# Two blocks on one core: each group's squares within its group, and the last group's steps in another order

**Profiler page.** How to read it: one execution, slowest core, us unless ns; L and a number is a source line. 1 busy time by engine, 2 the same in 40 slices (tenths; PEclk the granted TensorE clock), 3 DMA queues, 4 the chain that set the end, 5 groups by cost and what they waited for, 6 DMA issues and landing times.

```text
span 1983.7 us, 20839 instructions
## 1 busy us (share of the span) xinstructions
PE 1800.5 (91%) x8339; PEld 1055.0 (53%) x8339; DVE 704.7 (36%) x1327; ACT 555.4 (28%) x909; POOL 19.8 (1%) x50
## 2 busy tenths in 40 slices
PE   8878789999899998678999998989888889999888
PEld 7767678888787886557762322223232223332222
DVE  0366236650469999862122111111111111111111
ACT  1142312220253433254013332222232222232222
POOL 3000000000000000000000000000000000000000
PEclk9889899999999999899999999989999989899998
DMA  4220024444343433213866999999999999999995
GB/s 166 106 86 1 31 104 159 151 151 149 125 156 141 177 109 130 85 46 125 339 244 269 428 427 428 428 427 427 428 427 428 427 428 427 427 427 427 427 427 241
DMA packets 43789, 523.28 MB, mean 264 GB/s; under 512 B 4856, under 2 KB 5048, under 8 KB 5944
## 3 DMA queue, kind: packets, MB, share of 16 engines
q1 hardware_dynamic: 42336, 511.23, 63.0%
q10 hardware_dynamic: 1368, 10.85, 1.5%
HBM read 520.95 MB, written 1.12 MB: 263 GB/s over the span
## 4 chain that ended last, share of the span: by engine, by line
PE 80%; DVE 10%; issue 5%; ACT 3%; DVEq 2%; ACTq 0%; DMA 0%
PE psum L1001 24%; PE psum L976 12%; PE psum L506 11%; PE psum L764 10%; PE psum L739 4%; PE psum L849 3%; PE psum L984 3%; DVE arena L1755 3%; PE psum L721 2%; PE psum L940 1%; DVE arena L1743 1%; PE psum L540 1%; PE psum L531 1%; DVEq L1757 1%; PE psum L965 1%
## 5 line engine op out<-in xcount | busy, mean ns | idle before, releaser
L1001 PE MATMUL psum<-arena 128*34 128x512 f32 x2048 | 480.2, 622 | 76.6 <-issue 76.0
L1001 PEld LDWEIGHTS psum<-arena 128*34 128x34 f32 x2048 | 143.7, 116 | 387.3 <-issue 386.6
L764 PE MATMUL psum<-arena 128*128 128x272 f32 x1408 | 330.5, 395 | 8.6 <-DVE arena L1928 6.9
L764 PEld LDWEIGHTS psum<-arena 128*128 128x128 f32 x1408 | 267.8, 191 | 66.7 <-DVE arena L1928 7.3
L1455 DVE SCALAR_TENSOR_TENSOR arena<-psum,arena 34x512 f32<-34x512 f32 x64 | 43.8, 684 | 708.6 <-ACT arena L1072 708.6
L506 PE MATMUL psum<-arena 128*128 128x256 f32 x1120 | 247.7, 384 | 4.8 <-DVE arena L1470 3.8
L976 PE MATMUL psum<-arena 128*34 128x512 f32 x1024 | 248.1, 641 | 0.5 <-ACT arena L1429 0.5
L506 PEld LDWEIGHTS psum<-arena 128*128 128x128 f32 x1120 | 215.0, 192 | 37.0 <-issue 6.5
L976 PEld LDWEIGHTS psum<-arena 128*34 128x34 f32 x1024 | 61.8, 119 | 173.4 <-issue 171.9
L1418 ACT ACTIVATE arena<-psum 34x512 f32<-34x512 f32 x64 | 38.1, 596 | 360.3 <-PE psum L1001 360.3
L1755 DVE SCALAR_TENSOR_TENSOR arena<-arena 128x272 f32<-128x272 f32 x240 | 105.3, 498 | 4.4
(11 more groups left out here) (378 smaller groups left out, 1448.7 us busy)
## 6 DMA issues: line engine op xcount, KB each, us to landing
arena<-in_experts SPq DMA_DIRECT2D x192, 2048.0 KB, 34.1
arena<-in_panels SPq DMA_DIRECT2D x91, 1024.0 KB, 4.9
arena<-in_down_panels SPq DMA_DIRECT2D x8, 1408.0 KB, 6.1
arena<-scr ACTq DMA_DIRECT2D x4, 2176.0 KB, 9.5
out<-arena SPq DMA_DIRECT2D x2, 512.0 KB, 2.7
arena<-in_x_cols SPq DMA_DIRECT2D x1, 544.0 KB, 4.7
arena<-in_x_cols ACTq DMA_DIRECT2D x1, 544.0 KB, 5.0
arena<-in_w_norm_final ACTq DMA_DIRECT2D x1, 512.0 KB, 6.5
```

The costliest lines, as they stand in the source:

```text
L764: ins = mm(pair[k][:, b, 0:T], slot8[k][:, c, b * P:(b + 1) * P], src[:, c, :], start=c == 0, stop=c == DC - 1)
L1001: ins = mm(psum[64 * x:64 * x + CAP, p % 2, :], xg[:, c, :], r_up[t % RING][:, c, :], start=c == 0, stop=c == DC - 1)
```

**Timings so far.**

| what | us |
|---|---|
| median of 3 runs | 1986.23 (1985.75 to 1988.6) |
| the profiled execution | 1985.39 |
| its span | 1983.7 |
| TensorE busy in it | 1800.5 (91%) |
| VectorE busy | 704.7 (36%) |
| ScalarE busy | 555.4 (28%) |
| idle of TensorE before L764 (panels), most of it for L1928 | 8.6, of that 6.9 |
| idle of TensorE before L1001 (experts) | 76.6 |

**Reference program.**

```python
proj = rms_norm_2(h, w_norm_mix) @ w_in                # conf_a, conf_g, z, xbc, dt, gates
c = conf_a * sigmoid(conf_g)
c = depthwise_conv(c, w_conf_dw, b_conf_dw)            # 31 taps, 1024 channels
c = silu(layer_norm(c, conf_ln_g, conf_ln_b))
branch_conf = c @ w_conf_out
xbc = silu(depthwise_conv(xbc, w_ssm_conv, b_ssm_conv))   # 7 taps
xs, Bs, Cs = split(xbc)
y = bidir_ssd(xs, dt, dt_bias, a_log, Bs, Cs, d_skip)  # two scans, 4 groups of 8 heads
y = rms_norm_2(y * silu(z), w_ssm_norm)                # over all 2048 channels
branch_ssm = y @ w_ssm_out
merged = gates[..., :D] * branch_conf + gates[..., D:] * branch_ssm
h = h + merged @ w_out
h = h + expert_choice_ffn(rms_norm_2(h, w_norm_ffn), w_router, w_gate, w_up, w_down)  # 16 experts
```

**Modification.** The gate panel 4 goes from `MID_B[2]` to `MID_A[3]`. ScalarE squares a group right after that group's gating, no longer in the next group, and TensorE sums these squares ahead of the next group's second panel. The 62, 89 and 89 taps of groups 0, 1 and 2 stay as many and are dealt out at six places of a group instead of four; the signal that the convolution is done comes after the gating of group 2. The last group is written out by itself: TensorE does one panel before the mean's sum, `G[2]` takes both sums of the layer norm, and the turned copy of the first 16 tokens, the products and the scan's outputs come after them. The layer norm's gain, before eight operations of VectorE with the scale, is now in ScalarE's bias step, and VectorE multiplies by the scale in one operation.

```diff
-         _run("gate", 5, 7)]
+         _run("gate", 4, 7)]
...
-         _run("z", 5, 8) + _run("gate", 4, 5),
+         _run("z", 5, 8),
...
-TAPS = [(0, 14, 12, 36), (8, 20, 12, 49), (8, 20, 12, 49)]
+TAPS = [(0, 0, 14, 12, 14, 22), (16, 6, 16, 12, 16, 23), (16, 6, 16, 12, 16, 23)]
...
 # TensorE
-            for g in range(SG):
-                if g == 3:
-                    pe.wait_ge(ev("conf_conv"), after["conf_conv"] + 1)
-                    pe.wait_ge(ev("y_read"), after["y_read"] + 4 * g)
-                    sum_parts(G[2], cc, DC, T).then_inc(ev("mean_done"), 1)
+            for g in range(3):
                 turn_x(g)
                 mid_panels(MID_A[g][0:1])
-                if g == 3:
+                turn_x0(g)
+                if g:
                     ssm_sum(g - 1)
-                    pe.wait_ge(ev("mean_read"), after["mean_read"] + 1)
-                turn_x0(g)
-                if g < 3:
-                    mid_panels(MID_A[g][1:2])
-                    if g:
-                        ssm_sum(g - 1)
+                mid_panels(MID_A[g][1:2])
                 ssm_cb(g)
-                if g == 3:
-                    mid_panels(MID_A[g][1:2])
-                    pe.wait_ge(ev("sq_ready"), SQ["conf"] + 1)
-                    pe.wait_ge(ev("ssum_read"), after["ssum_read"] + 3)
-                    sum_parts(G[3], conf_t, DC, T).then_inc(ev("sum_ready"), 1)
-                    pe.wait_ge(ev("rs_ready"), 6)
                 mid_panels(MID_A[g][2:])
                 ssm_y(g)
                 mid_panels(MID_B[g])
+
+            turn_x(3)
+            mid_panels(MID_A[3][0:1])
+            pe.wait_ge(ev("conf_conv"), after["conf_conv"] + 1)
+            sum_parts(G[2], cc, DC, T).then_inc(ev("mean_done"), 1)
+            ssm_sum(2)
+            mid_panels(MID_A[3][1:2])
+            pe.wait_ge(ev("sq_ready"), SQ["conf"] + 1)
+            sum_parts(G[2], conf_t, DC, T).then_inc(ev("sum_ready"), 1)
+            mid_panels(MID_A[3][2:3])
+            pe.wait_ge(ev("rs_ready"), 6)
+            turn_x0(3)
+            ssm_cb(3)
+            mid_panels(MID_B[3][0:1])
+            ssm_y(3)
+            mid_panels(MID_B[3][1:])
...
 # ScalarE, groups 0 to 2 (cross_decays: cross_forward and cross_backward in one)
-                cross_forward(g)
                 copy_mid(MID_A[g][0:1])
-                cross_backward(g)
+                cross_decays(g)
                 own_decays(g)
...
-                if g:
-                    squares(g - 1)
                 copy_mid(MID_A[g][1:2])
...
-                    copy_mid(MID_B[g][1:3])
+                copy_mid(MID_B[g][1:2])
                 arg_exp(zt, "z", g + 1, "z_exp")
-                    copy_mid(MID_B[g][3:])
+                copy_mid(MID_B[g][2:4])
+                squares(g)
+                copy_mid(MID_B[g][4:])
...
 # ScalarE, group 3
+            first_rows(3)
+            copy_mid(MID_A[3][0:1])
+            act.wait_ge(ev("centred"), after["centred"] + 1)
+            A(conf_t, cc, ACT.Square).then_inc(ev("sq_ready"), 1)
+            cross_decays(3)
+            copy_mid(MID_A[3][1:2])
+            own_decays(3)
+            norm_scale(6, G[2], T)
+            z_ln(3)
+            copy_mid(MID_A[3][2:3])
+            act.wait_ge(ev("conf_scaled"), 1)
+            for c in range(DC):
+                A(cc[:, c, :], cc[:, c, :], ACT.Identity, scale=pcol("ln_g", c), bias=pcol("ln_b", c))
+            act.drain()
+            sigmoid_ln(conf_t, cc, "conf")
+            copy_mid(MID_B[3][0:1])
+            arg_exp(zt_last, "z", 4, "z_exp")
+            arg_exp(conf_t, "conf", 1, "csig_ready")
...
 # VectorE
                 ssm_x(g, 1)
-                if g == 3:
-                    centre()
                 ssm_e(g)
-                if g == 3:
-                    add_sum(g - 1)
+                conf_taps(TAPS[g][0])
                 ssm_x(g, 2)
                 if g < 2:
                     sigmoid_arg(glu_t, glu(g)[:, :, 1, :], "glu", g + 1)
-                if g < 3:
-                    conf_taps(TAPS[g][0])
+                conf_taps(TAPS[g][1])
...
                 ssm_out(g)
-                conf_taps(TAPS[g][1])
+                conf_taps(TAPS[g][2])
                 sigmoid_arg(six, gq[(g + 1) % 2], "group", g + 2)
-                conf_taps(TAPS[g][2])
+                conf_taps(TAPS[g][3])
                 silu(g + 1)
                 sigmoid_arg(zt, zT[:, 4 * g:4 * g + 4, :], "z", g + 1)
-                conf_taps(TAPS[g][3])
-                if g == 2:
-                    assert taps_done[0] == 240
-                    dve.nop().then_inc(ev("conf_conv"), 1)
+                conf_taps(TAPS[g][4])
                 z_silu(g, zt)
                 gated(g)
-
+                conf_taps(TAPS[g][5])
+
+            assert taps_done[0] == 240
+            dve.nop().then_inc(ev("conf_conv"), 1)
+            ssm_x(3, 0)
+            ssm_x(3, 1)
+            centre()
+            ssm_e(3)
+            add_sum(2)
             dve.wait_ge(ev("rs_ready"), 6)
-            dve.drain()
-            normed(lambda c: cc[:, c, :], lambda c: cc[:, c, :], "ln_g", T).then_inc(ev("conf_scaled"), 1)
+            TT(cc, cc, rs[:, 0:T].unsqueeze(1).to_broadcast([P, DC, T]), MUL).then_inc(ev("conf_scaled"), 1)
+            ssm_x(3, 2)
+            ssm_cbm(3)
+            dve.drain()
+            ssm_m(3)
             sigmoid_arg(zt_last, zT[:, 12:16, :], "z", 4)
             ssm_out(3)
             z_silu(3, zt_last)
```

More of the change, by code:

```diff
@@ L92 @@
              "conf_ready": ("bd_ready", 2), "conv6": ("conv_ready", 1), "csig_ready": ("expG_read", 1),
[L93 to L111, removed]
+             "diff_ready": ("scores_read", 2), "dt_copied": ("gate_w", 1), "dt_done": ("ba_done", 1),
+             "dt_exp": ("exps_ready", 2), "dt_ln": ("ez_ready", 1), "dt_neg": ("heads_copied", 2),
@@ new lines @@
+             "dt_w": ("kb_ready", 2), "dta_ready": ("mixed_ready", 1), "e_ready": ("Y_done", 14),
+             "esig_ready": ("gate_exp", 1), "ex_out": ("gexp_read", 1), "g6_ready": ("g6_ready", 0),
+             "gathered": ("dec_done", 2), "glu_exp": ("rn_ln", 4), "gsig_ready": ("o_copied", 2),
+             "h_ready": ("qk_ready", 1), "hacc_turned": ("expG_done", 1),
+             "htok_copied": ("probsT_copied", 6), "lgT_copied": ("probs_ready", 2),
+             "lgT_done": ("res_ready", 4), "lg_done": ("heads_done", 2), "lg_exp": ("raw1_ready", 1),
@@ new lines @@
+             "lg_shifted": ("shifted", 2), "ln_ready": ("silu_ready", 2), "m_ready": ("BT_ready", 14),
+             "mean_done": ("kk_done", 2), "mean_read": ("vn1_ready", 1), "merged_ready": ("vtok_ready", 2),
+             "oh_ready": ("oh_ready", 0), "oh_turned": ("kq_done", 2), "pads_ready": ("ffn_pad", 1),
+             "parts_squared": ("LT_ready", 2), "pos_turned": ("o_done", 2), "rfin_ready": ("rn_ready", 1),
+             "row_exp": ("ro_ln", 2), "rows_ready": ("st1_done", 1), "rst_ready": ("gsum_done", 1),
@@ new lines @@
+             "scattered": ("scattered", 0), "sig6": ("ro_ready", 1), "ss_ready": ("q_ready", 1),
+             "ssum_done": ("probsT_done", 6), "ssum_read": ("gate_w", 1), "tap_ready": ("tok_copied", 4),
+             "w0_ready": ("st1_copied", 1), "w_done": ("dec_read", 2), "x0_ready": ("Y_copied", 14),
+             "x_ready": ("PT_done", 14), "xg_ready": ("u_copied", 2), "xg_turned": ("rhs_ready", 1),
+             "xt_copied": ("XT_ready", 14), "xt_done": ("ro_sum", 2), "y_done": ("scores_done", 2),
@@ L114, in two_blocks @@
+             "y_read": ("ex12_ready", 2), "ysq_ready": ("aT_ready", 2), "z_exp": ("gate_ln", 1)}
 def two_blocks(nc, a, out):
@@ L1263, in first_rows, with cross_decays @@
                   gq[g % 2][:, 0:5, 0:META].unsqueeze(2).to_broadcast([P, 5, 8, META]), ACT.Copy).then_inc(ev("x0_ready"), 1)
-            def cross_forward(g):
+            def cross_decays(g):
                 act.wait_ge(ev("rbc_loaded"), 16 * (g + 1))
@@ L1268, in cross_forward @@
                     A(m_f1[:, h, P:2 * P], rbc[:, 0, h, META + P:T], ACT.Exp, bias=nct[:, 0, 8 * g + h:8 * g + h + 1])
-            def cross_backward(g):
                 for h in range(8):
@@ L1294, in squares @@
                 ins.then_inc(ev("yn_ready"), 1)
+            L1, L2 = slice(META, META + P), slice(META + P, T)
             A(rep16[0:META, :, :], ident[0:META, 0:META].unsqueeze(1).to_broadcast([META, 8, META]), ACT.Copy)
@@ L1330, in _ @@
                     sigmoid_ln(glu_t, glu_gate(g), "glu")
-                cross_forward(g)
-                if g == 3:
-                    act.wait_ge(ev("centred"), after["centred"] + 1)
-                    A(conf_t, cc, ACT.Square).then_inc(ev("sq_ready"), 1)
                 copy_mid(MID_A[g][0:1])
-                cross_backward(g)
+                cross_decays(g)
                 own_decays(g)
@@ L1339, in _ @@
                     arg_exp(glu_t, "glu", g + 1, "glu_exp")
+                copy_mid(MID_A[g][1:2])
+                if g < 2:
```

(42 more changed lines are left out.)

**Estimate beforehand.** VectorE's taps were taken to hold the last tap at about 833 us; the terms behind it put the output near 893 us instead of 897.66, 4.6 us sooner, with experts following: 1981.7 us, range 1977.5 to 1986.0.

**After the run.** About level: a run takes 0.21% less time than it did.

The change took the kernel from 1985.53 to 1981.54 us (medians of 20 runs each, ratio 0.9979, 95% interval 0.9970 to 0.9989). In a second comparison it took 1980.26 us against 1984.13 (12 and 17 runs, ratio 0.9987, interval 0.9974 to 1.0). So some 4 us are won by the medians; by the second ratio, whose interval reaches 1.0, it is 2.6 us. Single executions lie further apart than that: 1974.67 to 1986.01 us with the change.

A forecast was written before the change was run, and what follows sets the result against it.

The forecast's parts named there:

- VectorE paces the first three groups: From 595 to 898 us, VectorE is the late engine: 240 convolution taps at 0.455 us each, not made fewer.
- the removed wait in group 2: TensorE's 6.24 us wait for squares returns as about 8 us at the third product, with 16 taps before its scaling.
- the last tap would stay at about 833 us: End of the convolution on VectorE: signalled behind more gating but with fewer waits, so still at about 833 us.
- The sum behind it: On VectorE, 2 x 1.29 us of gating about cancels about 4 us saved on waits less 1 us lost in group 0.
- TensorE's wait of 15.05 us for the last tap: TensorE idle before the layer norm's mean sum until the convolution's last tap is done; most of 15.05 us stays.
- The stretch from the last tap to the output panels: Sums, panels, scan and layer norm from 833 us; output starts near 893 us instead of 897.66, 4.6 us sooner.
- the last group's scan outputs: Between the decay products and the last group's output and gating; put at 9.6 us.
- low clock behind a longer wait: With the third scaling's delay, it could push the last tap 5 us later, time 1988; chance of slower 0.08.
- turning the first samples, their scaling and three products: In the last group, between the panel after the second sum and the decay products; put at 4 us.
- The wait of about 10 us before the output panels: TensorE's wait before the first output panel, 6.86 us before the change, grows to about 10 us.
- The experts simply start sooner: Behind the output, experts stay paced by loads at 427 GB/s from a full ring and only start sooner.
- the earlier of the two removed waits: TensorE's 6.24 us wait before the sum of a group's squares, to be removed by squaring behind the group's own gating.

The follow-up runs named there:

- two halves: Against the kernel before: groups 0 to 2 of the change with the old last group, 1978.23 us; the changed last group with groups 0 to 2 as before, 1978.72 us.
- the kernel with the last group alone: Kernel before plus gate panel 4's move and the changed last group, group 2's squares at its head ahead of its decays: 1978.72 us, ratio 0.9968.

**Why the prediction was right, and what it left open.**

The main cause is one step of ScalarE. Before, the squares of group 2 stood in its program behind the last group's own decays. These decays wait for differences that VectorE takes only behind the centring, which needs the layer norm's mean. The gated product was ready at 836.2 us; the decays were let go at 851.49 us, and the squares began at 853.62 us, right behind them. TensorE waited 6.87 us for the squares. With this step alone taken ahead of the decays the kernel took 1978.40 us against 1984.98; with the first three groups changed, but for this step, and the last group as before, it took 1984.07 us, and the wait was 6.87 us again. In the profiles the step alone is worth 3.85 us at the first expert; where the rest of the 6.58 us between the medians comes from stays open. The squares did not pass the decays, though they were ready 17 us sooner. The Trainium skill's page "TensorE: Matmul & The Clock Gate", section "Architectural detail: the array is 16× 32×32, not 1× 128×128", calls the queues of ScalarE and VectorE strictly first in, first out. The trace agrees, 853.62 us against 836.2.

The forecast, point by point:

- The time: 1981.7 us was forecast, 1981.54 measured, a gain of 4.0 us where 4.5 was said.
- VectorE paces the first three groups, so the removed wait in group 2 would come back at the third product (about 8 us forecast, 6.59 measured) and the last tap would stay at about 833 us. Right: the layer norm's first sum, which waits for it, came 315.77 us into the block, 832.7 us on the clock of the profile before. The sum behind it held as well: VectorE's own waits in groups 1 and 2 fell from 4.0 to 0.3 us, those in group 0 grew by 0.7, and two gating steps of 1.29 us came ahead of the signal. With 55 of the taps left out both of TensorE's waits vanished, the layer norm began 18.75 us sooner and the kernel took 1958.17 us.
- Most of TensorE's wait of 15.05 us for the last tap would stay: 10.01 us did.
- The stretch from the last tap to the output panels: its forecast terms add up to 59.8 us, and it was 60.78, against 64.19 before. One term was mis-sized: the last group's scan outputs were put at 9.6 us and took 11.24 (867.73 to 878.97), because TensorE ran their first 4 us at a granted clock of 0.57 after a wait of 2.22 us. The forecast had counted low clock behind a longer wait, but not behind this one. That the sum came so near is in part luck: turning the first samples, their scaling and three products were put at 4 us and took 3.2. The wait of about 10 us before the output panels was 10.01.
- The experts simply start sooner, as forecast: 4.10 us in the first profile of the change and 3.28 in the second.

What the prediction left out is which part of the change wins. It added up the last group's new order as a whole and let the gain stand for it. Counted from the layer norm's first sum, the old order with group 2's squares early reaches the output panels after 59.15 us and the whole change after 60.78. So the new order of the sums, the layer norm's shorter scaling on VectorE and the new places of the taps win nothing to speak of on top; with the last group's new order and the old places of the taps it was 58.63 us, but at the first expert that kernel was no further ahead. Part of what TensorE no longer waits for inside the last group it waits for at its end: a panel that stood between the scan's outputs and the output panels now stands ahead of the scan's outputs, and the wait behind them is 10.01 instead of 6.86 us. And the earlier of the two removed waits was worth nothing: with its 6.24 us put back, the layer norm's first sum came 316.52 us into the block, where it was 316.50 before.

**What to carry to other kernels.**

When a wait is released by an engine that is mostly idle, look at when its operand was ready and at what stands before the operation in that engine's program: here a step that was ready 17 us sooner stood behind steps that needed another chain, and moving that one step was worth the whole rewrite. A wait removed upstream of a later wait for a slow engine can be worth nothing, as the 6.24 us here; count what comes after the last such wait. When two halves of a change each win as much as the whole, look for the one step that they share.

**What was not expected of the hardware.**

TensorE's granted clock fell after a wait of only 2.22 us: 1.00 during the wait and 0.57 and 0.58 in the 4 us behind it, in the two profiles of the kernel with the change, so most of these 4 us at the lower of the two levels (1.2 of 2.4 GHz). It cost 1.6 us each time. The same wait of 2.22 us in the kernel with the last group alone was followed by a clock of 1.00. A wait of 1.08 us at the same place in the kernel before left the small products at 1.57 us for 16. So the same wait can cost clock or not; what decides it is not shown here.

The runs differ by more than the change wins: in the profiles the second block began between 512.0 and 517.0 us with the same code ahead of it, and the experts took 932.4 to 937.3 us. Only stretches counted from the same instruction let a gain of 4 us be seen in single traces here.
